# Two products of 256 columns for one of 512

## The chip, the core and the metric

One core of a Trainium2 chip runs the whole program. TensorE multiplies 128x128 tiles into the eight banks of PSUM, ScalarE and VectorE read those banks, GpSimd works on the weights in SBUF, and DMA queues bring the weights from memory. The metric is the device time of one execution in microseconds; lower is better.

## The reference, cut to what matters

Two transformer blocks follow one another on 512 tokens of width 1024. The first has chunked attention beside a convolution, then a gated convolutional feed-forward part. The second has a linear recurrence (RWKV) beside sparse attention, a cross attention to 256 memory rows, and another feed-forward part. All is in f32. The change touches only dense projections such as these:

```python
z = h @ w_in + b_in
...
u = causal_dwconv(h @ w_up, w_dw, b_dw)
val, gt = jnp.split(u, 2, axis=-1)
return (jax.nn.gelu(gt) * val) @ w_down
```

Here h is 512 x 1024, w_up 1024 x 5632 and w_down 2816 x 1024.

## The kernel before

Activations lie transposed: 128 features on the partitions, 512 tokens along the free axis, so one tile of features is 128 x 512. Weights come as a stream of units of 128 x 1024 floats, one DMA of 512 KB each, into a ring W of four slots. A unit of an up projection holds eight 128 x 128 tiles that make 128 outputs from 1024 inputs; its eight inner tiles are summed in one bank of PSUM, 512 f32 values a partition, which is the whole bank. A unit of a down projection holds 128 inputs and all 1024 outputs: eight tiles, each for another bank, and 22 units are summed in the eight banks.

To keep f32 precision at the speed of a rounded type (fp32r), weights and activations are split into a high part (rounded) and a low part (the rest, rounded). A tile's contribution is then three products into the same bank: high weights by high activations, high weights by low activations, low weights by high activations. pe_split (L498) issues these three as L502, L503 and L504; in the first mixer pe_ring_unit (L900) issues them as L909, L910 and L911, pe_front as L965, L970 and L973, pe_first_gate as L1394 to L1396, and the projections of the recurrence as L2395 to L2397. GpSimd makes the high part WH (L451) and the low part WL_A or WL_C (L454) of each unit, with two halves of WH in turn: it may write a half again when TensorE is done with the unit before the last. The first product into a bank has start=True, which makes it overwrite what the bank held; all others add to it.

The order of the work on TensorE is written out by hand, unit after unit, with waits on semaphores ahead of a unit (weights split, bank read) and at some inner tiles of a stage's first unit (activations ready). The increment that frees a unit hangs on its last product. The up projections and the middle of the down projections are loops on TensorE's queue (Fori) with four units a turn; in the loops of the down projections the moving operand HID is addressed by the loop's count.

Other work stays plain f32 and isn't touched: keys and values of the cross attention (L1705, L415, products of 256 columns), attention scores and outputs, the recurrence in 64x64 tiles (L2079, L2124, L2134, L2156), the sums of squares, and small projections (L2585, L2605). A plain f32 product is recorded as two matmuls.

Of the kernel before, what the change touches and what calls it, by code (L numbers as in the profile page):

```python
# [25 lines left out]
S = 512  # L26
D = 1024
DT = D // P
# [153 lines left out]
def build_program(nc, stream, cols, const, onehot, c_rows, x_t, mem_t, line1, table2, w2a2, g2, cmp_w2, out, scratch, rows):  # L182

    with ExitStack() as ctx:
# [35 lines left out]
        XR = nc.alloc_sbuf_tensor_at("XR", [P, DT, S], F32R, offset=x_at)  # L220
        WR_LO = nc.alloc_sbuf_tensor_at("WR_LO", [P, W_SLOTS, D], F32R, offset=w_at)
        WR_HI = [nc.alloc_sbuf_tensor_at(f"WR_HI{k}", [P, D], F32R, offset=at)[:, :] for k, at in enumerate((sq_at + 8 * S, st_at))]
        BANKS = ctx.enter_context(nc.psum_tensor("banks", [P, 8, S], F32))
        psum = [BANKS[:, b, :] for b in range(8)]
# [266 lines left out]
        def split_of(stage, u):  # L491
# [3 lines left out]
                return WR_THIRD  # L495
            return WH[:, u % S_SLOTS, :], WL[stage][u % S_SLOTS]

        def pe_split(out_ap, stage, u, w, hi, lo, start, stop):  # L498

            w = slice(w * P, (w + 1) * P)  # L500
            w_hi, w_lo = (part[:, w] for part in split_of(stage, u))
            nc.tensor.matmul(out_ap, w_hi, hi, start=start, stop=False)  # L502
            nc.tensor.matmul(out_ap, w_hi, lo, start=False, stop=False)  # L503
            return nc.tensor.matmul(out_ap, w_lo, hi, start=False, stop=stop)  # L504

        def pe_unit_split(pe, stage, j, i, per, hi, lo, bank, ev_wait, first=0, ready=None):

# [386 lines left out]
        def ring_high(u, k):  # L894
            return FHI[:, u % W_SLOTS, k * P:(k + 1) * P]

        def ring_low(u, k):
            return WR_LO[:, u % W_SLOTS, k * P:(k + 1) * P]

        def pe_ring_unit(pe, u, hi, lo, bank, ev_wait, first=0, ready=None):  # L900

            pe.wait_ge(f_wlo, u + 1)
            if ev_wait is not None:
                pe.wait_ge(s_ev, ev_wait)
            n = len(hi)
            for k in range(n):
                if ready is not None:
                    ready(k)
                nc.tensor.matmul(bank, ring_high(u, first + k), hi[k], start=(k == 0), stop=False)  # L909
                nc.tensor.matmul(bank, ring_high(u, first + k), lo[k], start=False, stop=False)  # L910
                last = nc.tensor.matmul(bank, ring_low(u, first + k), hi[k], start=False, stop=(k == n - 1))  # L911
            return last

        def pe_front(pe):

            def warm(n):

                for _ in range(n):
                    nc.tensor.matmul(psum[6][:, :], ZERO[:, 3:4].to_broadcast([P, P]), ZERO[:, 3:4].to_broadcast([P, S]), start=True,
                                     stop=True)  # L920

            def token_sums(start):

                for b in range(4):
                    last = nc.tensor.matmul(psum[7][:, 2 * b:2 * b + 2], SQ[:, 3, b * P:(b + 1) * P], ZERO[:, 4:6],
                                            start=(start and b == 0), stop=(not start and b == 3))
                last.then_inc(g_sum, 3)

            pe.wait_ge(s_pool, 4)
            warm(8)  # L930
            pe.wait_ge(f_hat, 3)
            token_sums(True)
            pe.wait_ge(s_small, 48)
            nc.tensor.matmul(psum[4][0:H2, :], TAB[:, :], BIG[0:BUCKETS, 41, :], start=True, stop=True).then_inc(s_hot, 1)
            warm(1)
            pe.wait_ge(s_line2, 16)
            pe.wait_ge(s_sel, 3)
            nc.tensor.matmul(psum[5][:, 0:P], BIG[:, 64, 0:P], con("blk"), start=True, stop=True).then_inc(s_sel, 1)
            warm(2)
            pe.wait_ge(f_hat, DT - 2)  # L940
            token_sums(False)
            warm(1)
            pe.wait_ge(f_hat, DT - 1)
            nc.tensor.matmul(psum[7][:, :], con("ones"), ST[:, 1, :], start=True, stop=True).then_inc(g_sum, 2)
            warm(1)
            for k in range(DT):
                pe.wait_ge(f_h, k + 1)
                for u in range(FIRST):
                    if k % 4 == 0 and u == 0:
                        pe.wait_ge(first_full, 16 * (k // 4 + 1))  # L950
                    last = nc.tensor.matmul(psum[u][:, :], EW[:, u, k * P:(k + 1) * P], h_tiles[k], start=(k == 0),
                                            stop=(k == DT - 1))
                    if k == DT - 1:
                        last.then_inc(f_used, 1)
                if k < DT - 1:
                    last.then_inc(f_used, 1)
            bank = [psum[4 + u][:, :] for u in range(4)]
            for u in range(4):
                pe.wait_ge(f_whi, u + 1)
                if u < 2:  # L960
                    pe.wait_ge((s_tap0, s_sel)[u], (1, 5)[u])
                for k in range(DT):
                    if u == 0:
                        pe.wait_ge(s_act, BASE["qkv"].act + k + 1)
                    nc.tensor.matmul(bank[u], ring_high(u, k), H1P[0][k], start=(k == 0), stop=False)  # L965
            for u in range(4):
                for k in range(DT):
                    if u == 0:
                        pe.wait_ge(s_hlow, k + 1)
                    nc.tensor.matmul(bank[u], ring_high(u, k), h_lo[k], start=False, stop=False)  # L970
                pe.wait_ge(f_wlo, u + 1)
                for k in range(DT):
                    last = nc.tensor.matmul(bank[u], ring_low(u, k), H1P[0][k], start=False, stop=(k == DT - 1))  # L973
                last.then_inc(unit_done, 1)
            base = BASE["qkv"]
            for u in range(12):
                pe_ring_unit(pe, U0["qkv"] + u, H1P[0], h_lo, bank[u % 4], base.ev + u - 3).then_inc(unit_done, 1)
                if u in (9, 10):
                    pe.wait_ge(l_vec, (SUMMED, SQUARES_SUMMED)[u - 9])
                    pe.wait_ge(s_ev, base.ev + u)  # L980
                    nc.tensor.matmul(psum[u - 5][:, :], con("ones"), SQ[:, (0, 2)[u - 9], :], start=True, stop=True).then_inc(l_sum, 1)
            pe.wait_ge(s_ev, base.ev + 8)
            pe.wait_ge(s_pool, 6)
            pe.wait_ge(l_vec, SQUARES_SUMMED)
# [401 lines left out]
        def pe_first_gate(pe, half):  # L1386


            u, tiles_of = U0["mix1"], range(half * DT // 2, (half + 1) * DT // 2)
            if half == 0:  # L1390
                pe.wait_ge(p_max, 2 * len(units1))
                pe.wait_ge(f_wlo, u + 1)
            for k in tiles_of:
                nc.tensor.matmul(psum[0][:, :], ring_high(u, k), H1P[0][k], start=(k == 0), stop=False)  # L1394
                nc.tensor.matmul(psum[0][:, :], ring_high(u, k), h_lo[k], start=False, stop=False)
                last = nc.tensor.matmul(psum[0][:, :], ring_low(u, k), H1P[0][k], start=False, stop=(k == DT - 1))  # L1396
            if half:
                last.then_inc(unit_done, 1)

# [455 lines left out]
        h_lo = [HR[:, k, :] for k in range(DT)]  # L1855
# [26 lines left out]
        H1P = rtiles(46, 8, "H1_HI"), h_lo  # L1882
# [96 lines left out]
        for pair in range(H1 // 2):  # L1979
            parts = []  # L1980
            for qi in range(S // P):
                nk = P * (qi + 1)
                parts.append(dict(
                    q=[Q1[DH * c:DH * (c + 1), pair, qi * P:(qi + 1) * P] for c in range(2)],
                    k=[K1[DH * c:DH * (c + 1), pair, 0:nk] for c in range(2)], nk=nk,
# [7 lines left out]
        for pair in range(H2 // 2):  # L1993
            p, hg = pair // HG, pair % HG
            for qi in range(S // P):
                nk = P * (qi + 1)
                parts = []
                for br, (keys, vcol) in enumerate(((KS, 0), (KW, N_KV * DH))):
                    heads = [2 * HG * p + HG * c + hg for c in range(2)]
                    parts.append(dict(  # L2000
                        q=[QN[DH * c:DH * (c + 1), pair, qi * P:(qi + 1) * P] for c in range(2)],
# [357 lines left out]
        def pe_rprep(pe):  # L2359
# [23 lines left out]
            def unit(j, q):  # L2383
                n = 3 * j + q
                slot = (UK + n) % W_SLOTS
                lo = RLO if j < 2 else h_lo
                pe.wait_ge(n_lo, n + 1)
                if n == 0:
                    pe.wait_ge(g_lo, 2 * DT)
                if n == 6:  # L2390
                    pe.wait_ge(g_hi, 3 * DT)
                for k in range(DT):
                    beside(j, q, k)
                    at = slice(k * P, (k + 1) * P)
                    nc.tensor.matmul(psum[q][:, :], WR_HI[n % 2][:, at], XR[:, k, :], start=(k == 0), stop=False)  # L2395
                    nc.tensor.matmul(psum[q][:, :], WR_HI[n % 2][:, at], lo[k], start=False, stop=False)  # L2396
                    last = nc.tensor.matmul(psum[q][:, :], WR_LO[:, slot, at], XR[:, k, :], start=False, stop=(k == DT - 1))  # L2397
                return last

            def beside(j, q, k):  # L2400
# [1146 lines left out]
```

## Time and profile before

| what | value |
|---|---|
| median of 3 runs | 2242.41 us |
| lowest and highest | 2240.51 and 2244.24 us |
| the profiled execution's own time | 2245.13 us |
| its span, first to last instruction | 2243.4 us |
| mean granted clock of TensorE | 0.995 |

The profiled execution's time stands 1.7 us above its span, for what lies around the instructions. Busy shares are of the span. A matmul's time in the profile is from its start to its modelled last result, and neighbours overlap; the distance of two starts is what a product costs in a stream. Weight loads are listed apart (PEld), since they run beside the matmuls.

### The profile page before, as it was taken

The numbers are of one execution on the slowest core, as the hardware profiler recorded it, in microseconds if no ns is written. First come the engines' busy times: TensorE is split into PE (matmuls) and PEld (weight loads), VectorE is DVE, ScalarE is ACT, GpSimd is POOL, SyncE is SP. The second block draws the span as 40 slices with busy tenths as digits, with TensorE's granted clock in tenths as the row PEclk, the third lists the DMA queues.
The fourth block names the chain that finished last, engine by engine and source line by source line (L and its number), as shares of the span: only waits on it lengthen the run. The fifth ranks groups of instructions, "written<-read, shape, count | busy, mean of one in ns | idle before, by whom it ended". The sixth has DMA issues, their size and how long they took to land.

```text
span 2243.4 us, 40182 instructions
## 1 busy us (share of the span) xinstructions
PE 2192.8 (98%) x16148; PEld 1726.6 (77%) x16148; DVE 1147.4 (51%) x1718; ACT 775.9 (35%) x1355; POOL 1213.1 (54%) x681
## 2 busy tenths in 40 slices
PE   9999999999999999988889999999999999999999
PEld 4867887888888667788877575668887788888887
DVE  7985547555520457754344526772227638555500
ACT  5464323333310266533324226770002242333200
POOL 1964454788877200000024454568887358777776
PEclk9999999999999999999999998999999999999999
DMA  8444652333223332220002240003334212332232
GB/s 333 160 141 151 215 187 94 110 101 93 95 97 98 111 114 76 76 80 5 5 4 94 76 164 7 2 11 94 100 98 136 88 47 94 94 102 94 93 95 102
DMA packets 65424, 220.75 MB, mean 98 GB/s; under 512 B 6913, under 2 KB 9226, under 8 KB 65282
## 3 DMA queue, kind: packets, MB, share of 16 engines
q1 hardware_dynamic: 51072, 179.81, 24.3%
q10 hardware_dynamic: 9986, 24.82, 3.1%
q0 software_dynamic: 4224, 14.06, 1.8%
q8 instruction: 110, 1.80, 0.3%
q14 instruction: 32, 0.26, 0.0%
HBM read 213.09 MB, written 11.86 MB: 100 GB/s over the span
## 4 chain that ended last, share of the span: by engine, by line
PE 77%; POOL 11%; issue 8%; DVE 3%; DMA 1%; ACT 1%; POOLq 0%; DVEq 0%; SPq 0%; ACTq 0%
PE banks L502 12%; PE banks L503 12%; PE banks L504 12%; POOL WH L451 5%; POOL WL_A L454 3%; PE banks L2124 3%; PE banks L2079 3%; PE banks L711 2%; PE banks L909 2%; PE banks L693 2%; PE banks L911 2%; PE banks L750 2%; PE banks L910 2%; PE banks L2395 2%; PE banks L2396 2%
## 5 line engine op out<-in xcount | busy, mean ns | idle before, releaser
L451 POOL TENSOR_TENSOR WH<-W,ZERO 128x1024 fp32r<-128x1024 f32 x194 | 368.5, 1900 | 277.8 <-PE banks L504 244.9
L454 POOL TENSOR_TENSOR WL_A<-W,WH 128x1024 fp32r<-128x1024 f32 x138 | 339.4, 2459 | 10.9
L502 PE MATMUL banks<-HF,WH 128*128 128x512 f32 x704 | 275.9, 392 | 0.1
L503 PE MATMUL banks<-HF,WH 128*128 128x512 f32 x704 | 274.0, 389 | 0.0
L504 PE MATMUL banks<-HF,WL_A 128*128 128x512 f32 x704 | 273.9, 389 | 0.0
L487 POOL TENSOR_TENSOR WH<-W,ZERO 128x1024 fp32r<-128x1024 f32 x19 | 39.4, 2073 | 270.9 <-PE banks L2124 188.8
L876 POOL TENSOR_TENSOR WR_LO<-W,FRONT_HI 128x1024 fp32r<-128x1024 f32 x40 | 97.6, 2446 | 119.3 <-ACT FRONT_HI L870 119.3
L502 PEld LDWEIGHTS banks<-HF,WH 128*128 128x128 f32 x704 | 132.1, 188 | 28.4 <-POOL WL_A L454 0.5
L503 PEld LDWEIGHTS banks<-HF,WH 128*128 128x128 f32 x704 | 132.2, 188 | 27.4 <-issue 0.2
L504 PEld LDWEIGHTS banks<-HF,WL_A 128*128 128x128 f32 x704 | 132.1, 188 | 27.4
L454 POOL TENSOR_TENSOR WL_C<-W,WH 128x1024 fp32r<-128x1024 f32 x56 | 141.7, 2531 | 4.4
L502 PE MATMUL banks<-HID,WH 128*128 (+1 forms) x352 | 137.4, 390 | 0.9 <-POOL WL_A L454 0.9
L503 PE MATMUL banks<-HID,WH 128*128 (+1 forms) x352 | 137.0, 389 | 0.0
L504 PE MATMUL banks<-HID,WL_A 128*128 (+1 forms) x352 | 137.0, 389 | 0.0
L1648 DVE TENSOR_TENSOR HID<-SQ,HID 128x512 f32 x44 | 98.0, 2226 | 41.0 <-ACT HID L1605 41.0
L502 PE MATMUL banks<-HN_HI,WH 128*128 128x512 f32 x280 | 112.5, 402 | 0.9 <-DVE HR L2752 0.5
L503 PE MATMUL banks<-HR,WH 128*128 128x512 f32 x280 | 109.8, 392 | 0.0
L1626 DVE SCALAR_TENSOR_TENSOR SQ<-banks,PRM,SQ 128x511 f32<-128x511 f32 x66 | 49.3, 748 | 115.3 <-ACT SQ L1598 114.6
L3278 POOL DMA_DIRECT2D BIG<-g x1 | 0.5, 532 | 194.5 <-DVEq L399 194.5
L1598 ACT ACTIVATE SQ<-banks,PRM 128x512 f32<-128x512 f32 x66 | 51.2, 776 | 127.5 <-PE banks L504 84.3
L848 POOL TENSOR_SCALAR BIG<-BIG,SM,GT 128x128 f32<-128x128 f32 (+3 forms) x96 | 60.7, 644 | 57.6 <-DVE SM L810 57.6
L1537 DVE TENSOR_TENSOR SQ<-banks,SQ 128x512 f32<-128x512 f32 x16 | 11.0, 690 | 149.7 <-PE banks L504 121.0
(510 smaller groups left out, 5313.0 us busy)
## 6 DMA issues: line engine op xcount, KB each, us to landing
W<-stream SPq DMA_DIRECT2D x308, 512.0 KB, 3.5
BIG<-stream ACTq DMA_DIRECT2D x30, 512.0 KB, 4.9
BIG<-stream SPq DMA_DIRECT2D x20, 512.0 KB, 11.3
bias_rows<-bias_lines POOLq DMA_DIRECT2D x1, 4096.0 KB, 22.1
X<-x_t SPq DMA_DIRECT2D x2, 1024.0 KB, 7.5
BIG<-stream SPq DMA_DIRECT2D x2, 1024.0 KB, 11.7
bias_rows<-bias_lines POOLq DMA_DIRECT2D x1, 2048.0 KB, 16.0
BIG<-bias_rows POOLq DMA_DIRECT2D x1, 2048.0 KB, 11.5
```

The lines of the kernel that those rows point to most:

```text
L451: nc.gpsimd.tensor_tensor(WH[:, half, :], W[:, slot, :], ZERO[:, 0:1].to_broadcast([P, D]), ALU.add)\
L454: nc.gpsimd.tensor_tensor(WL[stage][half], W[:, slot, :], WH[:, half, :], ALU.subtract)\
L502: nc.tensor.matmul(out_ap, w_hi, hi, start=start, stop=False)
L503: nc.tensor.matmul(out_ap, w_hi, lo, start=False, stop=False)
L504: return nc.tensor.matmul(out_ap, w_lo, hi, start=False, stop=stop)
L848: ins = nc.gpsimd.tensor_scalar(p, p, SM[:, 32 + m:33 + m], part["gate"][c], ALU.mult, ALU.mult)
L876: nc.gpsimd.tensor_tensor(WR_LO[:, slot, :], W[:, slot, :], FHI[:, slot, :], ALU.subtract).then_inc(f_wlo, 1)
L1598: nc.scalar.activation(SQ[:, 2 * j + h, :], psum[2 * j + h][:, :], ACT.Identity, scale=taps(w, off + j, i, 2), bias=PRM[:, bass.ds(C0[b] + ...
L1626: nc.vector.scalar_tensor_tensor(t[:, 1:S], bank[:, 0:S - 1], taps(w, off + j, i, 1), t[:, 1:S], ALU.mult, ALU.add).then_inc(s_dve, 1)
L1648: nc.vector.tensor_tensor(HIDS[1][:, 2 * i + j, :], SQ[:, 2 * j, :], HIDS[0][:, 2 * i + j, :], ALU.subtract).then_inc(s_ev, 2)
L2079: return nc.tensor.matmul(out_ap[to:to + CHUNK, :], lhs(at, j), rhs(at, j), start=start, stop=stop)
L2124: last = nc.tensor.matmul(one_bank(b)(j)[lo:lo + CHUNK, :], lhs[1](lo, j), rhs[1](lo, j), start=True, stop=True)
```

## The change

A product of rounded operands that doesn't open its bank is issued as two products of 256 columns, one after the other, with the same weights; the first product of a bank stays whole. The same function stands in for all fifteen calls.

```diff
+        def by_halves(out_ap, w, x, start, stop):
+
+            if start:
+                return nc.tensor.matmul(out_ap, w, x, start=True, stop=stop)
+            for h in range(2):
+                at = slice(h * S // 2, (h + 1) * S // 2)
+                last = nc.tensor.matmul(out_ap[:, at], w, x[:, at], start=False, stop=stop and h == 1)
+            return last
...
-            nc.tensor.matmul(out_ap, w_hi, hi, start=start, stop=False)
-            nc.tensor.matmul(out_ap, w_hi, lo, start=False, stop=False)
-            return nc.tensor.matmul(out_ap, w_lo, hi, start=False, stop=stop)
+            by_halves(out_ap, w_hi, hi, start=start, stop=False)
+            by_halves(out_ap, w_hi, lo, start=False, stop=False)
+            return by_halves(out_ap, w_lo, hi, start=False, stop=stop)
...
```

The same replacement is made in pe_ring_unit, in pe_front (three calls), in pe_first_gate and in the recurrence's projections.

## Rows read from the trace of the kernel before

**Rows 1.** The page's head and busy time: us, share of the span, instructions.

```profile
span 2243.4 us, 40182 instructions
...
PE 2192.8 (98%) x16148; PEld 1726.6 (77%) x16148; DVE 1147.4 (51%) x1718; ACT 775.9 (35%) x1355; POOL 1213.1 (54%) x681
```

**Rows 2.** Table of stretches, second down projection and recurrence; its head names the columns.

```profile
core 0: us, PE busy (x) PEld busy (x) DVE busy (x) ACT busy (x) POOL busy (x), PEclk, DMA share, GB/s
2125.00:2225.00 100.00, 100.00 (x443) 82.55 (x442) 0.00 (x0) 0.00 (x0) 78.08 (x37) 1.00 0.30 95
1000.00:1100.00 100.00, 88.59 (x3389) 86.53 (x3386) 40.71 (x66) 33.04 (x57) 0.00 (x0) 1.00 0.02 5
```

**Rows 3.** Timeline of TensorE, first down projection: start, duration; 55 more lie between.

```profile
649.65 0.39 PE L503 MATMUL banks<-HID,WH 128*128 x1
...
662.35 0.39 PE L502 MATMUL banks<-HID,WH 128*128 x1
```

**Rows 4.** Timeline of all engines, first down projection.

```profile
699.92 2.40 POOL L454 TENSOR_TENSOR WL_A<-W,WH 128x1024 fp32r<-128x1024 f32 x1
...
700.21 0.19 PEld L502 LDWEIGHTS banks<-HID,WH 128*128 128x128 f32 x1
700.43 0.39 PE L502 MATMUL banks<-HID,WH 128*128 x1
700.43 0.19 PEld L503 LDWEIGHTS banks<-HID,WH 128*128 128x128 f32 x1
700.65 0.39 PE L503 MATMUL banks<-HID,WH 128*128 x1
...
703.39 1.89 POOL L451 TENSOR_TENSOR WH<-W,ZERO 128x1024 fp32r<-128x1024 f32 x1 [1.07 <-PE banks L504]
```

**Rows 5.** Whole span, one line each: L502, L909, L2395, L965, L1394; columns PE, PEld.

```profile
0.00:2243.40 2243.40, 681.34 (x1728) 324.72 (x1728) 0.99 0.30 98
0.00:2243.40 2243.40, 110.11 (x280) 52.55 (x280) 0.99 0.30 98
0.00:2243.40 2243.40, 80.01 (x192) 36.10 (x192) 0.99 0.30 98
0.00:2243.40 2243.40, 7.86 (x32) 6.01 (x32) 0.99 0.30 98
0.00:2243.40 2243.40, 3.37 (x8) 1.50 (x8) 0.99 0.30 98
```

**Rows 6.** Views of L502 and L1705 (ns, min/median/max), and L1705 in the timeline.

```profile
L502 PE MATMUL banks<-HF,WH x704: 387/389/794, 388.8 to 2118.7; 128*128 128x512 f32 x176
...
L1705 PE MATMUL banks<-H,W x160: 377/379/379, 364.1 to 779.7; 128*128 128x256 f32 x160
...
364.10 4.05 PE L1705 MATMUL banks<-H,W 128*128 128x256 f32 x18
```

**Rows 7.** Timeline of TensorE and stretch at the lower clock; four more lie between.

```profile
1178.42 0.63 PE L503 MATMUL banks<-HR,WH 128*128 128x512 f32 x1
...
1180.55 0.63 PE L502 MATMUL banks<-HN_HI,WH 128*128 128x512 f32 x1
...
1179.00:1180.00 1.00, 1.00 (x4) 0.81 (x3) 1.00 (x2) 0.38 (x2) 0.00 (x0) 0.50 0.00 0
```

**Rows 8.** Timeline of all engines where the second down projection begins, after a pause.

```profile
2124.04 0.50 PE L502 MATMUL banks<-HID,WH 128*128 128x512 f32 x1 [0.42 <-POOL WL_A L454]
2124.15 0.19 PEld L503 LDWEIGHTS banks<-HID,WH 128*128 128x128 f32 x1
2124.38 0.40 PE L503 MATMUL banks<-HID,WH 128*128 128x512 f32 x1
```

**Rows 9.** Timeline of weight loads under short f32 products (124 and 64 columns).

```profile
1208.70 1.86 PEld L2585 LDWEIGHTS banks<-BIG,W 128*128 128x128 f32 x16 [0.37 <-issue]
...
1175.36 1.86 PEld L2605 LDWEIGHTS banks<-BIG,CON 128*128 128x128 f32 x16 [2.41 <-DVEq L399]
```

**Rows 10.** View of L502, TensorE's queue: register operations, ns, min/median/max.

```profile
L502 PEldq FUSED_REGOPS  x32: 55/55/79, 643.0 to 2212.0; - x32
```

More of the change, by code:

```diff
@@ L908, in pe_ring_unit @@
                     ready(k)
-                nc.tensor.matmul(bank, ring_high(u, first + k), hi[k], start=(k == 0), stop=False)
-                nc.tensor.matmul(bank, ring_high(u, first + k), lo[k], start=False, stop=False)
-                last = nc.tensor.matmul(bank, ring_low(u, first + k), hi[k], start=False, stop=(k == n - 1))
+                by_halves(bank, ring_high(u, first + k), hi[k], start=(k == 0), stop=False)
+                by_halves(bank, ring_high(u, first + k), lo[k], start=False, stop=False)
+                last = by_halves(bank, ring_low(u, first + k), hi[k], start=False, stop=(k == n - 1))
             return last
@@ L964, in pe_front @@
                         pe.wait_ge(s_act, BASE["qkv"].act + k + 1)
-                    nc.tensor.matmul(bank[u], ring_high(u, k), H1P[0][k], start=(k == 0), stop=False)
+                    by_halves(bank[u], ring_high(u, k), H1P[0][k], start=(k == 0), stop=False)
             for u in range(4):
@@ L969, in pe_front @@
                         pe.wait_ge(s_hlow, k + 1)
-                    nc.tensor.matmul(bank[u], ring_high(u, k), h_lo[k], start=False, stop=False)
+                    by_halves(bank[u], ring_high(u, k), h_lo[k], start=False, stop=False)
                 pe.wait_ge(f_wlo, u + 1)
                 for k in range(DT):
-                    last = nc.tensor.matmul(bank[u], ring_low(u, k), H1P[0][k], start=False, stop=(k == DT - 1))
+                    last = by_halves(bank[u], ring_low(u, k), H1P[0][k], start=False, stop=(k == DT - 1))
                 last.then_inc(unit_done, 1)
@@ L1393, in pe_first_gate @@
             for k in tiles_of:
-                nc.tensor.matmul(psum[0][:, :], ring_high(u, k), H1P[0][k], start=(k == 0), stop=False)
-                nc.tensor.matmul(psum[0][:, :], ring_high(u, k), h_lo[k], start=False, stop=False)
-                last = nc.tensor.matmul(psum[0][:, :], ring_low(u, k), H1P[0][k], start=False, stop=(k == DT - 1))
+                by_halves(psum[0][:, :], ring_high(u, k), H1P[0][k], start=(k == 0), stop=False)
+                by_halves(psum[0][:, :], ring_high(u, k), h_lo[k], start=False, stop=False)
+                last = by_halves(psum[0][:, :], ring_low(u, k), H1P[0][k], start=False, stop=(k == DT - 1))
             if half:
@@ L2394, in unit @@
                     at = slice(k * P, (k + 1) * P)
-                    nc.tensor.matmul(psum[q][:, :], WR_HI[n % 2][:, at], XR[:, k, :], start=(k == 0), stop=False)
-                    nc.tensor.matmul(psum[q][:, :], WR_HI[n % 2][:, at], lo[k], start=False, stop=False)
-                    last = nc.tensor.matmul(psum[q][:, :], WR_LO[:, slot, at], XR[:, k, :], start=False, stop=(k == DT - 1))
+                    by_halves(psum[q][:, :], WR_HI[n % 2][:, at], XR[:, k, :], start=(k == 0), stop=False)
+                    by_halves(psum[q][:, :], WR_HI[n % 2][:, at], lo[k], start=False, stop=False)
+                    last = by_halves(psum[q][:, :], WR_LO[:, slot, at], XR[:, k, :], start=False, stop=(k == DT - 1))
                 return last
```

## The prediction

> **What bounds the kernel now.** I read the page's busy shares first: TensorE is busy for 98% of the span, and no other engine passes 54% (GpSimd; VectorE has 51%) [rows 1]. The page warns that a busy TensorE is not one at its peak, so the second view is the table of stretches. In 100 us of the second down projection it holds 443 matmuls at full granted clock while VectorE and ScalarE do nothing [rows 2]; the reader should see that the rate there is TensorE's own. The third view is the timeline. In the first down projection the start of one product and the start of the 56th after it lie 12.70 us apart [rows 3], so one product of 512 columns takes 12.70 / 56 = 226.8 ns. The 389 ns that the profile gives for one matmul [rows 6] is from its start to its last result, and overlaps the next.
>
> The same timeline shows how the work is laid [rows 4]. Each product has its own weight load, which starts with the product before it and is hidden beneath it. Two neighbours that use the same weights, L502 and L503, both load WH: nothing leaves out a repeated load. GpSimd's split of the next weights ends at 702.32 and its following instruction, at 703.39, waited 1.07 us for TensorE; GpSimd has that much to spare in each unit of 24 products (5.44 us).
>
> So the time hangs on ns per product. One row of each first product gives the count: 1728 + 280 + 192 + 32 + 8 = 2240 [rows 5], and each stands for three products, 6720 in all. Openers: one in 24 where a bank is closed after eight inner tiles; in the two down projections 22 units of eight tiles each, 352 x 3 products, share 16 banks, and in the first mixer's merge 64 x 3 products share 16 banks. The rest is 6720 - 1056 - 192 = 5472, a 24th of which is 228. So 260 stay whole and 6460 are halved. They take 6460 x 226.8 ns = 1465 us, 65% of the span. Each ns that a pair of halves differs from 226.8 is worth 6.46 us.
>
> **The change part by part.** It removes 6460 products of 512 columns with a weight load each, and adds 12920 of 256 columns with a weight load each. Columns, sums, evictions, waits and DMAs of data stay as they are; the semaphore increment hangs on the last half.
>
> *The columns.* At 2.4 GHz, the granted clock of these stretches, 512 columns take 213.3 ns and 256 take 106.7 ns. The product takes 226.8, so 13.5 ns are surplus. The question is what the surplus belongs to, and no row before shows a rounded product of 256 columns.
> - Plain f32 products of 256 columns take two array cycles a column, so the same 213.3 ns, and 18 of them take 4.05 us, the last one's 379 ns included: (4.05 - 0.379) / 17 = 215.9 ns [rows 6]. Their surplus is 2.6 ns. The rest of the rounded product's, 10.9 ns, comes with taking one column in each array cycle.
> - At the lower granted clock (0.50, that is 1.2 GHz) five rounded products take 2.13 us, 426 ns each [rows 7], and 512 columns at that clock are 426.7. There the surplus is gone. It is thus a supply that can't quite keep up at the higher clock, and it may act along all 512 columns or once at each start.
> - From a product's start to its result the rounded form has 389 - 213.3 = 175.7 ns beyond its columns, the f32 form 379 - 213.3 = 165.7 [rows 6]. And a product that came after a pause, with nothing before it, still took 0.23 us from the end of its load's hold to the next start (2124.15 to 2124.38) [rows 8]. So some 10 ns lie inside the instruction, between its first and last column, and not in the hand-over between two. That speaks for a loss along the stream, but doesn't exclude one pause after the first columns.
>
> I take the loss as proportional: a half then takes 106.67 + 2.6 + 10.9 / 2 = 114.7 ns, a pair 229.4, that is 2.6 ns more, one more hand-over. Its bounds: below, all 13.5 ns are proportional, and a pair stays at 226.8; above, all 13.5 are paid at each instruction, 120.2 ns a half.
>
> *The loads.* They double. Where products are too short to cover them, 16 loads of 128 columns take 1.86 us: (1.86 - 0.19) / 15 = 111.3 ns each, the same under products of 124 columns as under 64 [rows 9]. That is the floor under a half, and it is 3.4 ns below the 114.7 that I take: hidden, but with almost no room. Two floors make 222.6, the least that a pair can take.
>
> *Issue.* Twice as many instructions reach TensorE. In the recurrence 3389 matmuls start in 100 us, 29.5 ns each [rows 2]; one in 115 ns is far from that. In the down loops TensorE's queue works out addresses in registers, 55 ns an operation [rows 10], once for each unit of 24 products. If each half of a moving operand needed another, it would still be ahead of the 229 ns of a pair. I cost issue at nothing; its cover is the queue that runs ahead, and the 29.5 ns say how far it can.
>
> *Other engines.* A unit grows from 5.44 to 5.51 us, so GpSimd's spare 1.07 us grows. If halves were quicker, 24 x 4.2 ns = 0.1 us of it would go, and GpSimd would still not be the bound. Where TensorE idles (2243.4 - 2192.8 = 50.6 us in all) it waits for others, and those waits are neither shortened nor lengthened.
>
> The sum: 6460 x 2.6 ns = 16.8 us on the profiled execution's own 2245.1, thus 2262. That execution lies 2.7 us above the median of the runs, which makes it 2259; I say 2260.
>
> **The rivals.**
> 1. *The surplus is paid at each start* (28%). For it: it vanishes at the lower clock as a start-up that the slower array covers would, too, and the 10 ns inside the instruction could be one pause early in the stream. Against: the f32 form reads the same bytes and shows only 2.6 ns, and nothing in the rows shows such a pause. A half takes 120.1 ns, a pair 240.2, 13.4 more: 6460 x 13.4 = 86.6 us, 2332.
> 2. *The shorter stream loses nothing, and loads set the pace* (15%). This is the other side. The place is the 256-column stream itself: if the supply has a reserve at each start that carries 256 columns at full rate and runs dry only later, a half is 106.7 + 2.6 = 109.3 ns, below the load's 111.3, and the load decides: 222.6 a pair, 4.2 less, 6460 x 4.2 = 27 us, 2218. It decides for faster once a half takes less than 113.4 ns. For it: the loss is absent where the array is slower. Against: the 10 ns already inside a 512-column product don't tell when in the stream they fall. [...]
> 3. *Load and stream no longer overlap fully* (12%). With 111.3 against 114.7 ns any late start of a load is no longer covered. If a load is held back by all of the surplus, a half takes 111.3 + 13.5 = 124.8, a pair 249.6, 22.8 more: 147 us, 2392. For it: so far a load has 115 ns of slack beneath each product, so no row shows the two at the same length at the rate of one column a cycle. Against: under 124-column f32 products, 103.3 ns of array time, the load-bound pace is no worse than under 64 columns [rows 9].
>
> That the two halves would be run as one product, or the second load be left out, is excluded by the repeated loads of WH [rows 4].
>
> **How the numbers follow.** The forecast has 45%: from no difference (all proportional, 15%) to its own sum and a little beyond (30%). A measurement of this kernel tells differences above 0.2%, 4.5 us, that is 0.7 ns a pair, from none. Faster is the second rival and a grain of the others: 0.16. Same is the forecast's lower end: 0.16. Slower is the rest: 0.68. The range reaches down to 2218, the floor of the loads, and up to 2335, just past the first rival; what it leaves out is the third rival and its like, some 13%. The forecast's own range is 2240 to 2275.
>
> **What would show it.** In the timeline of either down projection the starts of two neighbouring halves should lie 114 to 116 ns apart, with a weight load under each. 120 ns means the first rival, 111 with loads end to end the second, 125 the third. The f32 stretches (keys and values of the cross attention, recurrence, scores) should keep their times. If the PE share falls and waits for GpSimd appear, the sum was made on the wrong engine; if "issue" grows in the loops, the queue doesn't run ahead as I take it to.

## The result, and the profile after

The change makes the kernel slower: 2318.49 us median (2315.22 to 2319.89, 4 runs) against 2243.32 us (2240.51 to 2248.49, 4 runs), a ratio of 1.033 with a 95% interval of 1.0308 to 1.0353. That is 75 us. The side was forecast and the range (2218 to 2335) holds it, but the size was not: the forecast's own sum was 16.8 us.

First the page of the kernel after, head and busy time, which answers to [rows 1]:

```profile
span 2315.4 us, 53166 instructions
...
PE 2264.9 (98%) x22608; PEld 2064.7 (89%) x22608; DVE 1150.4 (50%) x1718; ACT 777.5 (34%) x1355; POOL 1213.5 (52%) x681
```

TensorE has 22608 - 16148 = 6460 matmuls and as many loads more, the number that was counted. The other engines do the same work in the same busy time. The share of the weight loads rose from 77% to 89%.

Then the table of stretches: the second down projection and the recurrence, which answer to [rows 2].

```profile
core 0: us, PE busy (x) PEld busy (x) DVE busy (x) ACT busy (x) POOL busy (x), PEclk, DMA share, GB/s
2195.00:2295.00 100.00, 100.00 (x836) 100.00 (x835) 0.00 (x0) 0.00 (x0) 74.53 (x35) 1.00 0.29 90
1030.00:1130.00 100.00, 89.84 (x3420) 87.58 (x3419) 40.39 (x65) 33.48 (x58) 0.00 (x0) 1.00 0.02 5
```

The count takes in products that only touch the ends of the stretch; the starts of the 833 that begin within it lie 120.0 ns apart, at full granted clock and with no engine to wait for. The loads now fill the whole stretch; before, they filled 82.55 of 100 us. The recurrence keeps its rate.

The timeline of the second down projection, TensorE alone; rows with a count are merged.

```profile
2226.18 0.40 PE L504 MATMUL banks<-HID,WL_A 128*128 x2
2226.42 0.64 PE L504 MATMUL banks<-HID,WH 128*128 x4
2226.90 0.28 PE L504 MATMUL banks<-HID,WL_A 128*128 x1
```

Six halves start between 2226.18 and 2226.90, that is 120.0 ns each, where [rows 3] gave 226.8 for a whole product. So a pair takes 240.0 ns, 13.3 more than the 226.7 that whole products take in the first up projection of the kernel before (mean distance of 940 starts), and not the 2.6 more that were forecast.

What the whole pairs would cost at that price is 6460 x 13.3 = 86 us; the span grew by 72.0. The view of the recurrence's input XR shows one place where the price is lower:

```profile
L504 PE MATMUL banks<-XR,WR_LO x384: 277/282/285, 835.9 to 999.9; 128*128 128x256 f32 x192
...
L501 PE MATMUL banks<-XR,WR_HI x24: 388/392/799, 835.3 to 993.9; 128*128 128x512 f32 x24
```

The same view of the kernel before:

```profile
L2395 PE MATMUL banks<-XR,WR_HI x192: 388/394/795, 803.7 to 965.5; 128*128 128x512 f32 x192
...
L2397 PE MATMUL banks<-XR,WR_LO x192: 387/392/397, 804.3 to 965.9; 128*128 128x512 f32 x192
```

This stage runs from 835.3 to 999.9, 164.6 us; before, it ran from 803.7 to 965.9, 162.2. It grew by 2.4 us where its 552 pairs at 13.3 ns would be 7.3: whole products had not run at 226.7 there. The median distance of two starts in this stage was 231 ns for whole products and is 235 for pairs. Of the other 9 us of the difference, 3.2 lie in two stretches of plain work that took longer in the profiled execution of the kernel before: 0.9 us in the one from 139.2 us and 2.3 in the one from 1343.3. The granted clock there was 0.50 for 6.8 and 13.7 us before, and for none and 6.8 us after; whether the change has a part in that isn't shown. The rest is spread over many places and wasn't traced one by one.

GpSimd waits longer before its next split, 1.39 us where [rows 4] showed 1.07:

```profile
2225.94 1.90 POOL L451 TENSOR_TENSOR WH<-W,ZERO 128x1024 fp32r<-128x1024 f32 x1 [1.39 <-PE banks L504]
```

### The profile page after: what moved, and what is told of

Read it like the earlier page. It is cut to its first block, busy times and chain, and to the rows that moved or that the text cites. A ratio compares the mean times of both kernels' runs of the same rounds, so it can differ in the third digit from the quotient of the medians.

```text
span 2315.4 us, 53166 instructions
## 1 busy us (share of the span) xinstructions
PE 2264.9 (98%) x22608; PEld 2064.7 (89%) x22608; DVE 1150.4 (50%) x1718; ACT 777.5 (34%) x1355; POOL 1213.5 (52%) x681
## 4 chain that ended last, share of the span: by engine, by line
PE 81%; POOL 8%; issue 7%; DVE 2%; DMA 1%; ACT 1%; POOLq 0%; DVEq 0%; SPq 0%; ACTq 0%
PE banks L504 53%; POOL WH L451 5%; POOL WL_A L454 3%; PE banks L2133 3%; PE banks L2088 3%; PE banks L702 2%; PE banks L720 2%; PE banks L759 2%; PE banks L501 2%; PE banks L415 1%; PE banks L1714 1%; PE banks L573 1%; PE banks L2143 1%; PE banks L2569 1%; PE banks L2153 1%
## 5 line engine op out<-in xcount | busy, mean ns | idle before, releaser
L504 PE MATMUL banks<-HF,WH 128*128 128x256 f32 x2640 | 433.0, 284 | 0.0
L504 PEld LDWEIGHTS banks<-HF,WH 128*128 128x128 f32 x2640 | 372.4, 190 | 5.0 <-issue 0.5
L504 PE MATMUL banks<-HF,WL_A 128*128 128x256 f32 x1408 | 283.7, 283 | 0.0
L504 PEld LDWEIGHTS banks<-HF,WL_A 128*128 128x128 f32 x1408 | 218.5, 190 | 0.0
L504 PEld LDWEIGHTS banks<-HID,WH 128*128 128x128 f32 x1376 | 191.5, 192 | 1.6 <-POOL WL_A L454 0.9
L504 PE MATMUL banks<-HR,WH 128*128 128x256 f32 x560 | 113.4, 284 | 0.0
L504 PEld LDWEIGHTS banks<-HID,WL_A 128*128 128x128 f32 x704 | 109.8, 192 | 0.0
L504 PE MATMUL banks<-HN_HI,WH 128*128 128x256 f32 x490 | 99.7, 285 | 0.0
L504 PE MATMUL banks<-H_HI,WR_LO 128*128 128x256 f32 x512 | 98.6, 283 | 0.0
L504 PE MATMUL banks<-HR,FRONT_HI 128*128 128x256 f32 x512 | 98.5, 283 | 0.0
```

The costliest lines, as they stand in the source:

```text
L504: last = nc.tensor.matmul(out_ap[:, at], w, x[:, at], start=False, stop=stop and h == 1)
```

## The experiments

**Streams of products alone.** A program that only copies x to the output and runs 48 independent products of each kind, one kind after the other. It rounds x and a weight unit once and then holds nothing but lines such as these:

```diff
+            for k in range(N):
+                nc.tensor.matmul(bank(k, 256), wt(WR, k), XR[:, k % 8, 0:256], start=True, stop=True)
...
+            for k in range(N):
+                nc.tensor.matmul(bank(k, 256, 64), wt(WR, k, 64), XR[:, k % 8, 0:256], start=True, stop=True)
```

> This kernel leaves out the whole computation: it copies x to the output and runs streams of 48 independent products each, so only the distances of starts in its timeline count. Theory A (the surplus of about 13.3 ns is a start-up paid by each rounded product, whatever its length): 448, 384, 320, 288 and 256 columns take columns / 2.4 + 13.3 ns, that is 200, 173.3, 146.7, 133.3 and 120 ns; 256 columns stay at 120 ns when the weights have only 64 or 32 columns and the load is short; 192 and 128 columns come to the floor of the loads, 111 ns. Theory B (the load sets the pace: beneath a rounded stream a load of 128 columns needs 120 ns): 256, 192 and 128 columns all take 120 ns, and with weights of 64 or 32 columns 256 columns fall to 109 to 114 ns; 288 columns and more follow columns / 2.4 x 1.0625, 127.5 ns at 288, 170 at 384, 198 at 448. Theory C (a loss along the stream, as was predicted): 113 to 115 ns at 256 columns, which the changed kernel already excludes unless load and stream hinder each other. Plain f32 products of 256 columns serve as a control: 215.6 ns. Products of 16-bit operands: with a start-up of the 4-byte supply alone, 512 columns take about 216 ns and 256 about 109; if the start-up belongs to every one-pass product, 226.7 and 120.

The timeline of TensorE; "128*64 128x256" is 64 columns of weights under 256 columns of data. The distance of two streams' starts over 48 is the price of one product.

```profile
45.60 9.89 PE L63 MATMUL banks<-XR,WR 128*128 128x448 f32 x48
55.33 8.48 PE L65 MATMUL banks<-XR,WR 128*128 128x384 f32 x48
63.65 7.19 PE L67 MATMUL banks<-XR,WR 128*128 128x320 f32 x48
70.69 6.49 PE L69 MATMUL banks<-XR,WR 128*128 128x288 f32 x48
77.01 5.92 PE L71 MATMUL banks<-XR,WR 128*128 128x256 f32 x48
82.76 5.50 PE L73 MATMUL banks<-XR,WR 128*128 128x192 f32 x48
88.10 5.49 PE L75 MATMUL banks<-XR,WR 128*128 128x128 f32 x48
93.43 11.21 PE L77 MATMUL banks<-XR,WR 128*64 128x512 f32 x48
104.47 5.63 PE L79 MATMUL banks<-XR,WR 128*64 128x256 f32 x48
109.94 5.61 PE L81 MATMUL banks<-XR,WR 128*32 128x256 f32 x48
115.38 5.92 PE L83 MATMUL banks<-XR,WR 128*128 128x256 f32 x48
121.14 20.89 PE L85 MATMUL banks<-X,W 128*128 128x256 f32 x96
```

The control, plain f32 products, took (20.89 - 0.379) / 95 = 215.9 ns a recorded matmul, where 215.6 was expected. The rate behind "columns / 2.4" can be read from differences of 256 columns: 226.7 - 120.0 = 106.7 ns between whole products and halves in the kernels, 215.9 - 109.1 = 106.8 between 16-bit products of 512 and 256 columns (last section), so 2.4 columns a ns at a granted clock of 1.00. Under full loads 384 columns take 173.3 ns, 320 take 146.7 and 256 take 119.8, as A said; 448 took 202.7 and 288 took 131.7, where A gave 200 and 133.3 and B 198 and 127.5. 192 and 128 columns take 111, the pace that [rows 9] gave for loads beneath plain products (111.3), which refutes B: a load beneath a rounded stream was no slower. But with loads of 64 and 32 columns the same 256 columns take 114.0 and 113.3 ns, which refutes A as a start-up that each product pays whatever its load. So neither the stream under a short load nor the load alone needs 120 ns; a stream of 256 columns over a full load does.

**Halves in the down projections alone.** The helper halves only where pe_down sets a flag:

```diff
-            if start:
+            if start or not halved[0]:
...
+                    halved[0] = True
                     last = pe_split(psum[n][:, :], stage, u0 + j, n, HIDS[0][:, k, :], HIDS[1][:, k, :],
                                     start=start, stop=stop)
+                    halved[0] = False
```

> Halves only in the two down projections: 2 x 528 products less 16 openers, 1040 pairs. Theory A and theory B alike: 240 ns a pair in place of 226.7, 1040 x 13.3 = 13.9 us, 0.6% slower, about 2257, and it adds up with the rest (1040 of 6460 pairs cost 1040 / 6460 of the whole change's loss or a little more, since the down projections have no waits that could take some of it). If the loss came from something that grows with the whole program (instruction supply, later stages), the part would cost less than its share, 12.1 us, or nothing.

Measured 2256.84 against 2239.0, ratio 1.008 (1.0067 to 1.0094): 18 us, 15 at the interval's lower end, so the expected 13.9 lies just outside. The two traces, matched product by product, place it: in the profiled execution the two down projections take 6.5 and 6.6 us longer than in the kernel before, 13.1 us for the 1040 pairs, the same as in the trace of the whole change. What the medians have beyond that isn't in the down projections, and its cause isn't shown. The loss there needs nothing of the rest of the change.

**Its complement.** The same flag turned round: everything but the down projections.

> The complement of the run on the down projections: 5420 pairs halved, the down projections whole. If the loss is a price per pair that simply adds up, this part costs the whole change's loss less the down projections' share: 1.033 less 0.008, a ratio of about 1.025, some 56 to 62 us, where 5420 x 13.3 ns would be 72 us; the 11 us that are missing should lie in this part, in the recurrence's projections (whole products there already took 229 to 235 ns) and in waits on other engines, not in the down projections. If the parts did not add up, the two ratios would together differ from 1.033 by more than 0.003.

Measured 2303.8 against 2242.12, ratio 1.0277 (1.0261 to 1.0292), 62 us where 5420 x 13.3 ns would be 72. The two parts sum to 1.0357 and the whole is 1.033 (up to 1.0353): within the allowed 0.003, but only just. In the traces the down projections of this kernel take as long as before (0.0 us apart), and the stage of the recurrence's projections grows by 2.1 us where its 552 pairs would make 7.3: half of what is missing lies there, as said. That waits on other engines take up the other half isn't shown.

**Another cut.** 320 + 192 columns in place of 256 + 256:

```diff
-            for h in range(2):
-                at = slice(h * S // 2, (h + 1) * S // 2)
+            for h, at in enumerate((slice(0, 320), slice(320, S))):
```

> The whole change with the cut moved: 320 + 192 columns for each of the 6460 products. Theory A: 133.3 + 13.3 = 146.7 ns for the first, and for the second 80 + 13.3 = 93.3, raised to the floor of the loads, 111.3: 258.0 a product, 31.3 more than whole, 6460 x 31.3 = 202 us, about 2445 (a little less where waits take some). Theory B: 133.3 x 1.0625 = 141.7 and 120, 261.7 a product, 226 us, about 2469; in the timeline the short part shows 111 under A and 120 under B. Under a loss along the stream: 140 + 111 = 251, 157 us, about 2400.

Measured 2436.07 in one run against 2239.0: 197 us. Only A's sum, 202 less a little, is near; B's 226 and the 157 of a loss along the stream are not. The timeline doesn't divide a pair into 147 and 111 ns, as A had it: the short part's start is marked 171 ns after the long part's (median), and the next start 88 ns later. The whole pair can be read, in the timeline of the second down projection:

```profile
2300.12 0.40 PE L503 MATMUL banks<-HID,WH 128*128 128x320 f32 x2
...
2300.36 0.42 PE L503 MATMUL banks<-HID,WL_A 128*128 128x320 f32 x2
...
2300.62 0.42 PE L501 MATMUL banks<-HID,WH 128*128 128x512 f32 x1
```

From 2300.36 to 2300.62 a pair takes 0.26 us; over 6391 pairs of the trace the mean is 258.3 ns (258.0 was A's). That is also the sum of what the streams gave for 320 and 192 columns under full loads, 146.7 and 111.3, so this run excludes B and the loss along the stream alone, and says nothing of the load's part.

**A second set of streams**, more lengths and more widths of load:

> Again only streams of 48 independent rounded products; all else is left out but a copy of x to the output. The first set gave 120.0 ns at 256 columns under full loads but 113.4 under loads of 64 or 32 columns, 111.7 at 192 and 128 columns under full loads, and 226.7 at 512. Theory D (a loss of one sixteenth along the stream, and on top load and stream hinder each other when a full load fills nearly the whole product): under loads of 32 columns every length takes columns / 2.4 x 1.0625, 226.7 at 512, 198.3 at 448, 170.0 at 384, 141.7 at 320, 127.5 at 288, 113.3 at 256, 106 at 240, 85 at 192; at 256 columns the pitch rises from 113 towards 120 as the load grows from 64 over 96 to 112 and 128 columns; under full loads the excess over columns / 2.4 x 1.0625 shrinks as the product gets longer. Theory A (a start-up of 13.3 ns for each rounded product, smaller at 64 and 32 columns only because those run in another array layout): 96 and 112 columns of weights give 120 like 128; under loads of 32 columns the surplus is 6.7 ns at each length, 220.0 at 512 and 140.0 at 320. Theory E (the pitch snaps to multiples of 13.3 ns; 120.0, 146.7, 173.3 and 226.7 are 9, 11, 13 and 17 of them): 264 and 272 columns give 120.0 or 133.3 and nothing between, 352 gives 160.0, 416 gives 186.7. The second half of a tile, a shifted tile and alternating halves with the same weights twice should all give 120.0.

The timeline of TensorE:

```profile
79.16 6.18 PE L71 MATMUL banks<-XR,WR 128*128 128x272 f32 x48
85.18 5.92 PE L73 MATMUL banks<-XR,WR 128*128 128x264 f32 x48
90.94 5.92 PE L75 MATMUL banks<-XR,WR 128*128 128x256 f32 x48
...
123.65 11.28 PE L87 MATMUL banks<-XR,WR 128*32 128x512 f32 x48
134.77 9.87 PE L89 MATMUL banks<-XR,WR 128*32 128x448 f32 x48
144.48 8.49 PE L91 MATMUL banks<-XR,WR 128*32 128x384 f32 x48
152.80 7.04 PE L93 MATMUL banks<-XR,WR 128*32 128x320 f32 x48
159.68 6.46 PE L95 MATMUL banks<-XR,WR 128*32 128x288 f32 x48
165.98 5.81 PE L97 MATMUL banks<-XR,WR 128*32 128x256 f32 x48
171.63 5.30 PE L99 MATMUL banks<-XR,WR 128*32 128x240 f32 x48
...
181.00 3.04 PE L103 MATMUL banks<-XR,WR 128*32 128x128 f32 x48
183.88 5.75 PE L105 MATMUL banks<-XR,WR 128*96 128x256 f32 x48
189.48 5.81 PE L107 MATMUL banks<-XR,WR 128*112 128x256 f32 x48
195.13 5.61 PE L109 MATMUL banks<-XR,WR 128*64 128x256 f32 x48
200.57 5.92 PE L111 MATMUL banks<-XR,WR 128*128 128x256 f32 x48
206.33 5.87 PE L113 MATMUL banks<-XR,WR 128*128 128x256 f32 x48
```

At 256 columns the price rises with the load: (195.13 - 189.48) / 48 = 117.7 ns at 112 columns of weights, 116.7 at 96 by the same reckoning, 113.3 at 64 (200.57 - 195.13), 120.0 at 128. That is D's order and against A; the other array layout to which A put its lower values at 64 and 32 columns is a supposition that no run shows. D's sizes don't all hold: under loads of 32 columns 128 columns take (183.88 - 181.00) / 48 = 60.0 ns where D's formula gives 56.7, 256 took 117.7 this time, and 512 took 231.7 where it gives 226.7; 264 columns under full loads took 120.0 but 272 took 125.4, against E. The shifted tile took 118.8, the other two variants 120.0 and 119.8. Beside the full loads of the two sets, the loads of 32 columns also show how far the load's price reaches: 202.3 against 202.7 ns at 448 columns, 173.3 against 173.3 at 384, 143.3 against 146.7 at 320 and 131.3 against 131.7 at 288, one go each. A price of some ns thus shows at 256 and 320 columns and none at 288, though there the columns alone (288 / 2.4 = 120 ns) are only 9 ns longer than a load's 111. Since one form gave 113.3 and 117.8 in two goes, the next run repeats.

**Six goes of each kind.** 256 and 512 columns under loads of four widths, 24 products a go, each go after another short product that shifts it in time:

> Streams of 24 independent rounded products, each kind six times with another disturbance ahead of it; all else is left out but a copy of x to the output. The two earlier sets left open how much of the 13.3 ns that a half of 256 columns pays hangs on its weight load: under loads of 32 columns it took 113.3 ns in one set and 117.8 in the other, under 64, 96, 112 and 128 columns 113.4, 116.0, 117.8 and 120.0. Theory D (the load beneath a half costs it time, more the longer it is): over the six goes the means at 256 columns rise from 32 or 64 columns of weights to 128 by 3 ns or more, each go under 128 columns gives 119 to 120.5, and at 512 columns the width of the load makes no such difference. Theory A (each product pays the same start-up, loads have no part): at 256 columns all widths have the same mean, 118 to 120, and the low values are chance. Theory F (the pitch depends on how the streams happen to fall in step, and little else): goes of one kind differ among themselves by as much as kinds do, 3 ns or more, at 512 columns too.

The first go in the timeline of TensorE:

```profile
35.62 3.05 PE L70 MATMUL banks<-XR,WR 128*128 128x256 f32 x24
...
39.02 2.96 PE L73 MATMUL banks<-XR,WR 128*96 128x256 f32 x24
...
42.33 2.89 PE L76 MATMUL banks<-XR,WR 128*64 128x256 f32 x24
...
45.57 2.90 PE L79 MATMUL banks<-XR,WR 128*32 128x256 f32 x24
...
48.81 5.65 PE L82 MATMUL banks<-XR,WR 128*128 128x512 f32 x24
...
54.80 5.71 PE L85 MATMUL banks<-XR,WR 128*96 128x512 f32 x24
```

From the starts of the last 20 products of each go, in ns, mean of six goes and the lowest and highest of them:

| columns of weights | 256 columns | 512 columns |
|---|---|---|
| 128 | 119.7 (119.6 to 120.0) | 227.2 (226.7 to 227.8) |
| 96 | 116.1 (115.7 to 116.3) | 230.0 (229.9 to 230.3) |
| 64 | 114.0 (113.3 to 116.6) | 230.0 (229.8 to 230.3) |
| 32 | 114.2 (113.3 to 117.8) | 231.6 (231.5 to 231.8) |

From start to end the loads last 192, 161, 134 and 108 ns in this trace, from 128 columns down to 32. At 256 columns D stands: the full load costs 5.7 ns over one of half its columns, and its six goes don't overlap with those of 96 columns. At 512 columns a shorter load gains nothing; the full load is even the quickest. F accounts for single goes under short loads (116.6, 117.8), not for the order.

**The same in the kernel.** Each half uses 96 of the 128 columns of its weights, except in the product that closes a bank, so a quarter of most sums is left out:

```diff
-                last = nc.tensor.matmul(out_ap[:, at], w, x[:, at], start=False, stop=stop and h == 1)
+                m = P if stop else 96
+                last = nc.tensor.matmul(out_ap[0:m, at], w[:, 0:m], x[:, at], start=False, stop=stop and h == 1)
```

> The change, but each half (except those of the product that closes a bank) uses 96 of the 128 columns of its weights, so it leaves a quarter of the outputs' sums out; columns of the moving operand, number of instructions and waits stay. 6200 pairs have the shorter load. Theory D (load and stream hinder each other at nearly equal length): 116 ns a half as in the second set of streams, 6200 x 2 x 4.0 = 50 us less than the change, about 2268. Theory A (a start-up of each product): no difference from the change, about 2318. If the change in array columns itself costs something at each opener and closer, 260 x 2 switches of some 90 ns add up to 47 us, and D would be hidden; the distance of starts in the timeline then still tells it.

Measured 2275.99 against 2242.69, ratio 1.014 (1.012 to 1.0161): 42 us less than with full loads at the same number of instructions, columns and waits. A expected none of it, D 50. The timeline of the second down projection; 96 halves start from the first row to the second:

```profile
2200.29 0.63 PE L505 MATMUL banks<-HID,WH 128*96 x4
...
2211.43 0.62 PE L505 MATMUL banks<-HID,WH 128*96 x4
```

(2211.43 - 2200.29) / 96 = 116.0 ns a half, what D and the streams gave, where the change has 120.0. The 90 ns a switch that were allowed for are what the kernel before shows between plain products with 128 and with 64 columns of weights: L711 starts every 0.11 us up to 155.88, and L750 follows 0.20 us later, at 156.08. Here a price of changing between 96 and 128 columns doesn't show: the 512-column openers and the full halves that close a bank mostly start 112 to 121 ns after the halves before them, as the halves among themselves do.

## Why the prediction was right in side and wrong in size

- *TensorE is the bound, 6460 pairs, 6.46 us per ns*: right. 12920 halves and 260 openers ran, the loss follows the pairs part by part, and GpSimd's and the other engines' work moved with TensorE.
- *Issue costs nothing*: right. The down loops, with their register operations, run at 120.0 ns a half, the streams without loops at 119.7 to 120.0.
- *The columns, 114.7 ns a half*: right under short loads. 114.0 and 114.2 ns were measured with loads of 64 and 32 columns. No view gives the array's clock in GHz; what the prediction calls 2.4 and 1.2 GHz was measured as columns a ns: 256 more in 106.7 ns at a granted clock of 1.00, and 512 in 426 at 0.50 [rows 7]. Two array cycles a column for plain f32 were measured as twice the time: 215.9 ns for 256 columns, 109.1 for 16-bit ones. That 10.9 ns of the surplus come with one column in each cycle is refuted by the 16-bit products: 512 columns at that rate took 215.9 ns, a surplus of 2.6. The supply that can't keep up, and its reserve in the second rival, were the author's reading of the lower clock; no run shows either. A loss along the stream is there: under loads of 32 columns the surplus over columns / 2.4 grows from 60.0 - 53.3 = 6.7 ns at 128 columns to 231.6 - 213.3 = 18.3 at 512.
- *The loads, "hidden, but with almost no room"*: this is the term that failed. A floor of 111.3 ns under a half of 114.7 was taken as no cost. With a full load beneath it a half takes 119.7 to 120.0, 5.7 more than with a load of half as many columns, though a full load alone goes at 111 ns. Two loads a pair make 11.4 ns, 6460 x 11.4 = 74 us; the term was put at 0. In the kernel itself, narrowing the loads to 96 columns took 42 us of the 75 away. The step from "a load is shorter than the half above it" to "it costs nothing" is what was wrong; why the two hinder each other stays open.
- The right side owes little to the forecast's own reason, one more hand-over in each pair. Without the full load's part two halves take 2 x 114.0 = 228.0 ns, 1.3 more than a whole product and not 13.3. And a whole product under a load of 64 columns takes 230.0, more than under its full load; why 512 columns gain from a full load isn't shown.
- *First rival, a start-up at each start, 2332*: its number was near (120.1 a half), its reason fell with the short loads. That the range holds the result is luck in so far as this rival alone had stretched it to 2335. Under full loads the surplus does look fixed, 13.3 ns at 256, 320, 384 and 512 columns, but at 264, 288 and 448 it is 10.0, 11.7 and 16.0, and at 256 a good part of it belongs to the load. One reason that the prediction gave against this rival was misread: the f32 form doesn't read the same bytes in the same time, since the 215.9 ns of a recorded one take in 256 columns and not 512.
- *Third rival, load and stream no longer overlap fully*: the one that comes nearest in its reason, at about half of its price; it was put at 147 us (124.8 ns a half) and 12%, and 75 were measured.
- *Second rival, 111.3 a half*: excluded. No rounded stream of 256 columns went below 113.3 ns in any go, whatever its load.

What stays open is what the load and the stream share. Narrower weights shorten the load and also narrow the output. Two results speak against the output alone: at 512 columns narrower weights gain nothing, and 16-bit products write the same 128 x 256 output in 109.1 ns (last section). No run narrows the one without the other for rounded products. No version found here beats the kernel before: under full loads, a column costs more at each shorter length tried than at 512.

## What to carry to other kernels

A load that is shorter than the product above it isn't free for that reason alone: rounded products of 256 columns (114.0 ns over a short load) and full loads (111 ns) together cost 119.7 to 120.0, so the longer of the two is no bound from above. Near equal length doesn't always cost: at 288 columns no price showed. Before products are cut, time a stream of the cut product with its real load, and once more with a narrower load: the difference is the price of the load. Where TensorE is the bound and each rounded product loads 128 columns of weights, the widest product that a bank holds was the cheapest per column here: 226.7 / 512 = 0.443 ns at 512 columns, 0.452 at 448, 0.451 at 384, 0.469 at 256.

## What the runs showed of the hardware that was not expected

Rounded 4-byte products and 16-bit products differ in rate at the same number of columns. In the first set of streams 47 recorded products of 512 columns of 16-bit operands took 10.31 us, (10.31 - 0.379) / 46 = 215.9 ns each, where rounded ones take 226.7:

```profile
142.08 10.31 PE L87 MATMUL banks<-XB,WB 128*128 128x512 bf16 x47
152.22 5.40 PE L89 MATMUL banks<-XB,WB 128*128 128x256 bf16 x48
```

At 256 columns they take (5.40 - 0.273) / 47 = 109.1 ns, so for them two halves would cost 2.3 ns more than one whole, close to the 2.6 that were forecast here. Their weights load faster, too: 98 ns from start to end where those of rounded products take 188 (the second number behind the bar), so these streams don't tell which of the two, product or load, makes the difference.

```profile
L91 PEld LDWEIGHTS banks<-XR,WR 128*128 128x128 f32 x48 | 8.9, 188 | 1.8
...
L87 PEld LDWEIGHTS banks<-XB,WB 128*128 128x128 bf16 x48 | 4.7, 98 | 5.6
```

The distances of rounded products are also steady: over the six goes with full loads 226.7 to 227.8 ns for whole ones and 119.6 to 120.0 for halves, with other values (229.8 to 231.8 and 113.3 to 117.8) when the load is narrower.
